# Down projection of two SwiGLU blocks per layer as Strassen products, with the weight-block sums moved from VectorE to GpSimd

## The chip, the cores and the metric

The kernel runs on one core of a Trainium2 chip. The metric is the device time of one execution in microseconds. TensorE multiplies, VectorE (DVE), ScalarE (ACT) and GpSimd (POOL) work elementwise, SyncE (SP) issues the loads and stores.

## What is computed

Two request groups (512 and 256 tokens, each with 16 meta tokens in front: 528 + 272 = 800 tokens) run through a trunk of two layers. Each layer has an FFN, a mixer (windowed attention and pooling in the first, a Fourier transform in the second) and another FFN, so that there are four FFNs, numbered 0 to 3:

```python
def swiglu(x, w_gate, w_up, w_down):
    return (jax.nn.silu(x @ w_gate) * (x @ w_up)) @ w_down
...
    for layer in range(DEPTH):
        h = h + 0.5 * swiglu(rms_norm(h, norm_ffn1[layer]), ...)
        ...
        h = h + 0.5 * swiglu(rms_norm(h, norm_ffn2[layer]), ...)
    return rms_norm(h, norm_final)[:, N_META:]
```

D_MODEL is 1024 (8 tiles of 128), D_FF is 2816 (22 tiles). All is float32.

## The kernel before

Everything lies transposed: features on the partitions, the 800 tokens on the free axis, cut into two halves of 392, 400 or 384 columns. Every float32 matmul is three matmuls of a rounded type: each operand is split into a high part (a rounding copy, on ScalarE) and a low part (operand minus high part, on VectorE), and high x high, high x low and low x high are added up in PSUM. So every weight block passes ScalarE (`weight_hi`, L691) and VectorE (`weight_lo`, L1040) first. A unit is such a block of up to 512 columns; units have six slots (`NS`), and a unit's slot is free when TensorE has used the unit six before it.

An FFN takes its 22 D_FF tiles in chunks of 5, 5, 6 and 6. For each tile, gate and up are one product of a 2 x 2 block matrix (weights A11 to A22, inputs B11 to B22), of which 20 tiles are computed by Strassen's scheme in seven products, in the order P1, P5, P6, P3, P7, P2, P4, twelve matmuls each (`product`, L1648 to L1650); the first two tiles of an FFN (`LEAD`) are plain (L1667). The weights of four of the seven are sums of blocks, S1, S2, S4, S3, made on VectorE (`weight_sum`, L1024 to L1032); the sum forms of the inputs are made once per FFN. The weight low of a unit overwrites its sum in place.

After a tile's products ScalarE copies partial results out of PSUM, VectorE adds the rest from PSUM (g2 at L1328 after P3, g1 at L1337 after P2, `up_first` at L1207 after P4, `up_second` at L1212 and L1214), scales by the norm, ScalarE applies SiLU, VectorE multiplies gate by up (L1221), ScalarE makes the high part of the product (L788) and VectorE the low part (`act_low`, L1227). At the end of a chunk the down projection runs over its tiles: for each of the 8 output tiles the chunk's tiles are accumulated in PSUM, both token halves (`token_halves`, L1571), and VectorE adds the result to h (`add_to_h`, L1190, L1196).

The order on each engine is that of the program text: `ffn` in the blocks of ScalarE, VectorE and TensorE walks the same tiles, and `weights_to(n)` in it makes the weight highs up to four units, the lows up to three units and the sums up to five units ahead of TensorE. Semaphores carry the dependences. SyncE loads a whole tile's weights (four quarters, 1 MB) into one of two buffers. After FFN 3 the final norm follows: squares, their sum (L1072), statistics by matmuls (L1600), variance (L1165), a power on GpSimd (L579), a diagonal (L1173), a broadcast by matmuls (L1610), a copy (L1183) and the scaling of h (L1552), then stores.

Of the kernel before, what the change touches and what calls it, by code (L numbers as in the profile page):

```python
# [8 lines left out]
P = 128  # L9
# [4 lines left out]
TH = T // 2  # L14
# [73 lines left out]
CHUNKS = (5, 5, 6, 6)  # L88
CHUNK_AT = (0, 5, 10, 16)
CMAX = max(CHUNKS)  # L90
# [16 lines left out]
FORM_AT = {"B11": 0, "B21": 1, "B22": 2, "T1": 3, "T2": 4, "T3": 5, "N4": 6, "B12": 6}  # L107
LEAD = 2
# [5 lines left out]
SUM_AHEAD, HI_AHEAD, LO_AHEAD = 5, 4, 3  # L114
RAW_COLS = 4 * QUARTER
N_IN = 10
N_TABLE = 4
FK = 9


@dataclass
class Unit:
# [3 lines left out]
    load: int  # L126
# [3 lines left out]

W_UNITS = []

LOADS = []
LAST_UNIT = {}
GU = [[0] * FF_TILES for _ in range(N_FFN)]
DN = [[[0] * KD for _ in CHUNKS] for _ in range(N_FFN)]
# [3 lines left out]
def plan_ffn(f):  # L140
    for c, n in enumerate(CHUNKS):
        for j in range(CHUNK_AT[c], CHUNK_AT[c] + n):
            GU[f][j] = len(W_UNITS)
            for kind in LEAD_OF[j] if j < LEAD else WEIGHT_OF:
                W_UNITS.append(Unit(kind, len(LOADS), QUARTER_AT.get(kind, 0), QUARTER))
            LOADS.append((("gate_up", f, j), RAW_COLS))
            LAST_UNIT[len(LOADS) - 1] = len(W_UNITS) - 1
        for m in range(KD):
            DN[f][c][m] = len(W_UNITS)
            at = (m % 2) * n * P  # L150
            for k in parts_of(n):
                W_UNITS.append(Unit("raw", len(LOADS), at, k * P))
                at += k * P
            if m % 2:
                LOADS.append((("down", f, c, m // 2), 2 * n * P))
                LAST_UNIT[len(LOADS) - 1] = len(W_UNITS) - 1

# [20 lines left out]
TABLE_LOAD = len(LOADS)  # L178
for _r in range(N_TABLE):
    LOADS.append((("tables", _r), 1408))  # L180
for _m in range(KD):
    WF.append(len(W_UNITS))
    W_UNITS.append(Unit("even", len(LOADS), 0, 4 * P))
    W_UNITS.append(Unit("raw", len(LOADS), 8 * P, P))
    W_UNITS.append(Unit("odd", len(LOADS), 0, 4 * P))
    LOADS.append((("w_fourier", _m), FK * P))
    LAST_UNIT[len(LOADS) - 1] = len(W_UNITS) - 1
plan_ffn(3)
N_UNITS = len(W_UNITS)
# [59 lines left out]
def build(nc, x, gains, sinks, ident_in, alibi_in, alibi_end_in, sink_end_in, edges_in, pool_w_in,  # L249
          tables, gate_up, down5, down6,  # L250
# [18 lines left out]
    def as32(ap):  # L269
# [4 lines left out]
    raw = [sb(f"raw{s}", [P, RAW_COLS]) for s in range(2)]  # L274
# [165 lines left out]
    def raw_cols(u):  # L440
        return raw[u.load % 2][:, u.at:u.at + u.cols]
# [1601 lines left out]
```

## Time and profile before

| | |
|---|---|
| median of 3 runs | 2498.39 us (2497.73 to 2498.93) |
| profiled execution | 2496.05 us, its span 2494.2 us |
| granted TensorE clock, mean | 0.992 |
| TensorE busy | 2447.4 us, 13732 matmuls |
| VectorE busy | 1614.8 us, 2814 instructions |
| ScalarE busy | 992.1 us, 1864 instructions |
| GpSimd busy | 80.2 us, 85 instructions |
| moved by DMA | 166.40 MB, mean 67 GB/s |

A matmul's recorded duration overlaps that of the next one, so the pace is read from how many start in a stretch. An operation of VectorE also starts a little before the record of the one ahead ends; what it costs in a row of others is the distance from start to start.

### The profile page before, as it was taken

How to read it: one execution, taken by the hardware profiler on the slowest of the kernel's cores; microseconds unless marked ns; L12 is line 12 of the kernel's file. 1: busy time of each engine (PE TensorE's matmuls, PEld its weight loads, DVE VectorE, ACT ScalarE, POOL GpSimd, SP SyncE). 2: the span in 40 equal slices, each digit the busy share in tenths (PEclk: the TensorE clock that was granted, in tenths of full speed). 3: DMA queues.
4: the chain of work that ended last, by engine and by line, in shares of the span. 5: the costliest groups of instructions: out<-in, count | busy, mean ns of one | idle time of the engine just before them, and what ended most of it. 6: DMA issues, size and time to landing. Idle time of an engine off the chain costs nothing.

```text
span 2494.2 us, 35149 instructions
## 1 busy us (share of the span) xinstructions
PE 2447.4 (98%) x13732; PEld 2406.7 (96%) x13732; DVE 1614.8 (65%) x2814; ACT 992.1 (40%) x1864; POOL 80.2 (3%) x85
## 2 busy tenths in 40 slices
PE   9999999999899999999999999999999999999997
PEld 8999999999489999999999999999999999999996
DVE  8665765753746756574767575756756876576574
ACT  6333433431744434342444342433443543343341
POOL 0000000005000000000000000000013000000000
PEclk9999999999999999999999999999999999999998
DMA  3211121221011111121121211111221221112121
GB/s 122 77 68 63 65 85 51 73 97 68 18 35 51 60 68 60 68 73 64 64 73 51 77 61 67 68 68 66 70 66 48 78 77 63 65 68 85 51 73 65
DMA packets 28819, 166.40 MB, mean 67 GB/s; under 512 B 3568, under 2 KB 3952, under 8 KB 16368
## 3 DMA queue, kind: packets, MB, share of 16 engines
q1 hardware_dynamic: 28656, 164.17, 18.8%
q8 instruction: 110, 1.80, 0.3%
q14 instruction: 53, 0.43, 0.1%
HBM read 160.88 MB, written 3.28 MB: 66 GB/s over the span
## 4 chain that ended last, share of the span: by engine, by line
PE 73%; issue 21%; DVE 4%; ACT 1%; DMA 0%; POOL 0%; POOLq 0%; DVEq 0%; SPq 0%; ACTq 0%
PE banks L1571 29%; PE banks L1650 12%; PE banks L1649 12%; PE banks L1648 12%; PE banks L1667 3%; PE banks L1564 2%; PE banks L1762 1%; ACT xf_hi L735 1%; DVE sum_sq_x L1072 1%; DVE xf_lo L1086 0%; DVE w_lo L1040 0%; PE banks L1740 0%; PE banks L1600 0%; PE banks L1728 0%; PE banks L1610 0%
## 5 line engine op out<-in xcount | busy, mean ns | idle before, releaser
L1649 PE MATMUL banks<-xf_lo,w_hi 128*128 128x400 f32 (+2 forms) x2240 | 766.9, 342 | 0.0
L1650 PE MATMUL banks<-xf_hi,w_lo 128*128 128x400 f32 (+2 forms) x2240 | 765.0, 342 | 0.0
L1648 PE MATMUL banks<-xf_hi,w_hi 128*128 128x400 f32 (+2 forms) x2240 | 764.2, 341 | 0.0
L691 ACT ACTIVATE w_hi<-raw 128x512 fp32r<-128x512 f32 (+3 forms) x572 | 314.6, 560 | 365.8 <-PE banks L1571 365.7
L1650 PEld LDWEIGHTS banks<-xf_hi,w_lo 128*128 128x128 f32 x2240 | 422.4, 189 | 0.0
L1649 PEld LDWEIGHTS banks<-xf_lo,w_hi 128*128 128x128 f32 x2240 | 420.4, 188 | 0.0
L1648 PEld LDWEIGHTS banks<-xf_hi,w_hi 128*128 128x128 f32 x2240 | 420.1, 188 | 0.0
L1571 PE MATMUL banks<-act_hi,w_lo 128*128 128x400 f32 (+2 forms) x1408 | 366.4, 341 | 0.0
L1571 PE MATMUL banks<-act_lo,w_hi 128*128 128x400 f32 (+2 forms) x1408 | 366.2, 341 | 0.0
L1571 PE MATMUL banks<-act_hi,w_hi 128*128 128x400 f32 (+2 forms) x1408 | 365.7, 341 | 0.0
L1040 DVE TENSOR_TENSOR w_lo<-raw,w_hi 128x512 fp32r<-128x512 f32 (+3 forms) x572 | 344.6, 617 | 19.5 <-ACT w_hi L691 19.4
L691 ACT ACTIVATE w_hi<-w_sum 128x512 fp32r<-128x512 f32 x336 | 209.9, 629 | 300.2 <-DVE w_sum L1032 117.8
L1571 PEld LDWEIGHTS banks<-act_hi,w_hi 128*128 128x128 f32 x1408 | 258.5, 188 | 0.0
L1571 PEld LDWEIGHTS banks<-act_hi,w_lo 128*128 128x128 f32 x1408 | 258.0, 188 | 0.0
L1571 PEld LDWEIGHTS banks<-act_lo,w_hi 128*128 128x128 f32 x1408 | 258.0, 188 | 0.0
L1040 DVE TENSOR_TENSOR w_lo<-w_sum,w_hi 128x512 fp32r<-128x512 f32 x336 | 230.7, 690 | 1.0 <-ACT w_hi L691 1.0
L1227 DVE TENSOR_TENSOR act_lo<-act,act_hi 128x800 fp32r<-128x800 f32 (+2 forms) x88 | 86.2, 979 | 172.9 <-ACT act_hi L788 172.9
L1196 DVE SCALAR_TENSOR_TENSOR h<-banks,h 128x392 f32<-128x392 f32 (+3 forms) x224 | 72.6, 384 | 133.1 <-PE banks L1571 133.1
L1190 DVE SCALAR_TENSOR_TENSOR h<-banks,h 128x800 f32<-128x800 f32 x64 | 63.4, 990 | 134.5 <-PE banks L1571 134.5
L843 ACT ACTIVATE g<-banks 128x400 f32<-128x400 f32 (+2 forms) x80 | 40.0, 500 | 205.8 <-PE banks L1650 205.8
L1024 DVE TENSOR_TENSOR w_sum<-raw 128x512 f32<-128x512 f32 x80 | 55.0, 687 | 81.4 <-PE banks L1571 50.5
L788 ACT ACTIVATE act_hi<-act 128x800 fp32r<-128x800 f32 (+2 forms) x88 | 75.3, 856 | 35.1 <-DVE act L1221 35.1
(188 smaller groups left out, 2610.0 us busy)
## 6 DMA issues: line engine op xcount, KB each, us to landing
raw<-gate_up_dram SPq DMA_DIRECT2D x86, 1024.0 KB, 4.8
raw<-down_dram SPq DMA_DIRECT2D x32, 768.0 KB, 4.2
raw<-down_dram SPq DMA_DIRECT2D x32, 640.0 KB, 3.9
raw<-w_in_dram SPq DMA_DIRECT2D x5, 1024.0 KB, 4.8
raw<-w_fourier_dram SPq DMA_DIRECT2D x8, 576.0 KB, 3.8
raw<-w_out_dram SPq DMA_DIRECT2D x4, 1024.0 KB, 4.7
h<-x_dram SPq DMA_DIRECT2D x8, 400.0 KB, 7.2
y_dram<-h SPq DMA_DIRECT2D x8, 400.0 KB, 2.5
```

The lines of the kernel that those rows point to most:

```text
L691: A.activation(w_hi[:, n % NS, 0:u.cols], source, ACT.Copy).then_inc(w_hi_done, 1)
L788: A.activation(act_hi[:, t, 0:W], act32[:, t, 0:W], ACT.Copy).then_inc(act_hi_done, 1)
L1024: ins = V.tensor_tensor(out, quarter(u, "A21"), quarter(u, "A22"), ALU.add)
L1040: V.tensor_tensor(w_lo[:, n % NS, 0:u.cols], source, as32(w_hi[:, n % NS, 0:u.cols]), ALU.subtract).then_inc(w_ready, 1)
L1190: return V.scalar_tensor_tensor(two(h[:, m, :]), slot(2 + m % 2), 0.5, two(h[:, m, :]), ALU.mult, ALU.add)
L1196: last = V.scalar_tensor_tensor(h[:, m, t:t + n], banks[:, 4 + 2 * (m % 2) + half, c:c + n], 0.5, h[:, m, t:t + n], ALU.mult, ALU.add)
L1227: V.tensor_tensor(act_lo[:, t, 0:W], act32[:, t, 0:W], as32(act_hi[:, t, 0:W]), ALU.subtract).then_inc(act_ready, 1)
L1571: ins = M.matmul(banks[:, bank + half, 0:cols], a, b[:, half * cols:(half + 1) * cols], start=first and j == 0, stop=last and j == 2)
L1648: M.matmul(out, a_hi, b_hi, start=fresh and k == 0, stop=False, skip_group_check=True)
L1649: M.matmul(out, a_hi, b_lo, start=False, stop=False, skip_group_check=True)
L1650: ins = M.matmul(out, a_lo, b_hi, start=False, stop=k == KP - 1, skip_group_check=True)
L1667: ins = M.matmul(banks[:, bank + half, 0:C], a_lo if p == 2 else a_hi, b, start=kind[2] == "1" and k == 0 and p == 0, stop=kind[2] == "2" ...
```

## The change

Of the 22 D_FF tiles, 16 now form four chunks of four; the last six stay one plain chunk. In a chunk of four the down projection is a Strassen product too. Its contraction is cut in even and odd tiles (two pairs k = 0, 1), its 8 output tiles in two groups of four (`GROUPS`), each two blocks of two (`mu`), its tokens in the two halves. Per group there are seven products of twelve matmuls (`down_group`). The forms of the activations (T1 = B12 - B11, T3 = B12 - B22, T2 = B22 - T1, N4 = B21 - T2) are made on VectorE (`act_sum`) and split as all operands are (`act_form_high`, `act_form_low`); the high and low parts of B22, T2 and T3 are made in one instruction each. For the first pair this is done while the second and third tile of the chunk run (`even`, `odd`), for the second pair during the fourth tile and at its end (`last`). Each product is added to h out of PSUM by VectorE (`down_adds`), before TensorE accumulates the next one onto the same bank.

All sums of weight blocks, of gate/up and of down, are made on GpSimd (`weight_sums`). Since the low part overwrites the sum, the low of S1 and S2 now waits for the sum made from it. Loads come by quarters into a ring of six (`plan_load`, `RING`). The last plain chunk of FFN 3 runs over the first token half and then over the second (`ending`), with the final norm of each half behind it.

```diff
-CHUNKS = (5, 5, 6, 6)
+CHUNKS = (4, 4, 4, 4, 6)
...
+RING = 6
...
+def plan_strassen(what):
+    of = {name: plan_load((*what, name), QUARTER) for name in ("A21", "A11", "A22", "A12")}
...
+        if c < PLAIN_CHUNK:
+            for g in range(GROUPS):
+                DS[f][c][g] = plan_strassen(("down", f, c, g))
...
 @block.sync
+        def load(n):
+            x = LOADS[n]
+            for before in x.over:
...
+                if before in LAST_UNIT:
+                    sp.wait_ge(w_ready, LAST_UNIT[before] + 1)
+                if before in LAST_SUM:
+                    sp.wait_ge(sum_made, LAST_SUM[before])
+            sp.dma_start(raw[:, x.at:x.at + x.cols], source(x.what)).then_inc(raw_full[x.place], 16)
...
 @block.gpsimd
+        def weight_sum(n):
+            u, out = W_UNITS[n], w_sum[:, n % NS, :]
+            if n >= NS:
+                pool.wait_ge(unit_done, n - NS + 1)
...
+            if u.kind == "S1":
+                ins = nc.gpsimd.tensor_tensor(out, quarter(u, "A21"), quarter(u, "A22"), ALU.add)
...
+            ins.then_inc(sum_made, 1)
...
 @block.vector
         def weight_lo(n):
             u = W_UNITS[n]
             dve.wait_ge(w_hi_done, n + 1)
+            if u.kind in ("S1", "S2"):
+                dve.wait_ge(sum_made, SUM_AT[n + 1])
...
         def weights_to(k, limit=N_UNITS):
             while made[0] <= min(k + LO_AHEAD, limit - 1):
-                while summed[0] <= min(made[0] - LO_AHEAD + SUM_AHEAD, limit - 1):
-                    if W_UNITS[summed[0]].kind[0] == "S":
-                        weight_sum(summed[0])
-                    summed[0] += 1
                 weight_lo(made[0])
                 made[0] += 1
...
+            def act_form_low(j, name):
...
+                forms = slice(at, at + 3) if name == "B22" else slice(at, at + 1)
+                V.tensor_tensor(act_lo[:, forms, k, 0:C], act32[:, forms, k, 0:C], as32(act_hi[:, forms, k, 0:C]),
+                                ALU.subtract).then_inc(act_ready, 1)
...
+            def down_adds(c, g, q):
+                d, (name, row, half) = down_at(f, c, g), DOWN_ADDS[q]
+                for mu in range(2):
...
+                    for _, c0, t, n in parts:
+                        last = V.scalar_tensor_tensor(h[:, m, t:t + n], banks[:, bank, c0:c0 + n], 0.5,
+                                                      h[:, m, t:t + n], ALU.mult, ALU.add)
+                    last.then_inc(strassen_added, 1)
...
                     V.tensor_tensor(g[:, C:W], banks[:, SUM53, 0:C], g[:, C:W], ALU.add).then_inc(g2_done, 1)
+                    if even:
+                        act_form_low(j - 1, "B11")
+                    if odd:
+                        act_sum(j - 1, J - 1, "T3")
+                        act_sum(j - 1, J - 1, "T2")
                     weights_to(n0 + 4)
...
+                    if odd:
+                        act_sum(j - 1, J - 1, "N4")
+                        act_form_low(j - 1, "T1")
                     weights_to(n0 + 5)
...
+                    if odd:
+                        act_form_low(j - 1, "B22")
                     weights_to(n0 + 6)
+                    if odd:
+                        act_form_low(j - 1, "B21")
+                        act_form_low(j - 1, "N4")
+                    if last and split:
+                        product_half(j, J, 1)
+                        act_sum(j, J, "T3")
+                        act_sum(j, J, "T2")
+                        act_form_low(j, "T1")
+                        up_first(j, J)
+                        product_half(j, J, 0)
+                        act_sum(j, J, "N4")
+                        act_form_low(j, "B22")
...
 @block.tensor
+            def down_group(c, g):
...
+                for q, name in enumerate(PRODUCTS):
+                    pe.wait_ge(w_ready, n0 + q + 1)
+                    form, fresh = FORM_OF[q], name in ("P1", "P5", "P2")
+                    for mu in range(2):
...
+                        elif not fresh:
+                            read = {"P6": "P1", "P3": "P5", "P7": "P6", "P4": "P7"}[name]
+                            pe.wait_ge(strassen_added, added_down(d, PRODUCTS.index(read), mu))
+                        out = banks[:, down_bank(d, DOWN_ADDS[q][0], mu), 0:C]
+                        for k in range(2):
+                            if g == 0 and mu == 0:
+                                part = "B22" if form in ("T2", "T3") else form
+                                pe.wait_ge(act_ready, act_at(f, c, k, part))
...
+                        ins.then_inc(unit_done if mu else down_part, 1)
```

Where instructions come to stand, at two places of VectorE's program in FFN 0; L numbers of the second and fourth list are those of the changed kernel.

VectorE in a gate/up tile that is not the last of its chunk, before, from the add of P3 (L1328) to the scaling of the next tile (L1309):

```order
L1328 TENSOR_TENSOR g<-banks,g 128x392 [waits copied,unit_done]
L1027 TENSOR_TENSOR w_sum<-w_sum,raw 128x512 [waits sum_made,raw_full1,unit_done]
L1040 TENSOR_TENSOR w_lo<-raw,w_hi 128x512 [waits w_hi_done]
L1030 TENSOR_TENSOR w_sum<-raw,w_sum 128x512 [waits sum_made,raw_full1,unit_done]
L1040 TENSOR_TENSOR w_lo<-w_sum,w_hi 128x512 [waits w_hi_done]
L1337 TENSOR_TENSOR g<-banks,g 128x392 [waits unit_done]
L1032 TENSOR_TENSOR w_sum<-raw 128x512 [waits raw_full1,unit_done]
L1040 TENSOR_TENSOR w_lo<-w_sum,w_hi 128x512 [waits w_hi_done]
L1207 TENSOR_TENSOR up<-banks,rstd 128x392 [waits unit_done]
L1309 TENSOR_TENSOR g<-g,rstd 128x784 [waits g2_done,g1_done]
```

Here the weight sums stand between the lows that they serve. The same stretch in the third tile of a chunk of four, changed (L1437 is `act_sum`, L1447 `act_form_low`, L1227 `weight_lo`):

```order
L1642 TENSOR_TENSOR g<-banks,g 128x392 [waits copied,unit_done]
L1437 TENSOR_TENSOR act<-act 128x392 [waits prod_done]
L1437 TENSOR_TENSOR act<-act 128x392 [waits act_summed,prod_done]
L1227 TENSOR_TENSOR w_lo<-raw,w_hi 128x512 [waits w_hi_done]
L1437 TENSOR_TENSOR act<-act 128x392 [waits act_summed,prod_done]
L1447 TENSOR_TENSOR act_lo<-act,act_hi 128x392 [waits act_summed,act_hi_done]
L1227 TENSOR_TENSOR w_lo<-w_sum,w_hi 128x512 [waits sum_made,w_hi_done]
L1659 TENSOR_TENSOR g<-banks,g 128x392 [waits unit_done]
L1447 TENSOR_TENSOR act_lo<-act,act_hi 128x3x392 [waits act_summed,act_hi_done]
L1227 TENSOR_TENSOR w_lo<-w_sum,w_hi 128x512 [waits sum_made,w_hi_done]
L1447 TENSOR_TENSOR act_lo<-act,act_hi 128x392 [waits act_summed,act_hi_done] x2
L1391 TENSOR_TENSOR up<-banks,rstd 128x392 [waits unit_done]
```

Three weight sums are gone from this stretch, and three sums and four low parts of activation forms, one of them triple, have come in.

VectorE at the end of a chunk before, from the add of P2 (L1337) to the low part of the last product, with which the down projection can go through:

```order
L1337 TENSOR_TENSOR g<-banks,g 128x392 [waits unit_done]
L1340 TENSOR_TENSOR g<-g,rstd 128x392 [waits g1_done]
L1040 TENSOR_TENSOR w_lo<-raw,w_hi 128x384 [waits w_hi_done]
L1207 TENSOR_TENSOR up<-banks,rstd 128x392 [waits unit_done]
L1221 TENSOR_TENSOR act<-up,g 128x784 [waits up2_scaled,up1_done,silu_done]
L1040 TENSOR_TENSOR w_lo<-raw,w_hi 128x256 [waits w_hi_done]
L1227 TENSOR_TENSOR act_lo<-act,act_hi 128x784 [waits act_hi_done]
```

One product and one low part close the chunk. And changed (L1423 is `product_half`, L1391 `up_first`, L1472 the add of P1 in `down_adds`):

```order
L1662 TENSOR_TENSOR g<-g,rstd 128x392 [waits g1_done]
L1227 TENSOR_TENSOR w_lo<-w_sum,w_hi 128x512 [waits sum_made,w_hi_done]
L1423 TENSOR_TENSOR act<-up,g 128x392 [waits up2_scaled,silu_half]
L1437 TENSOR_TENSOR act<-act 128x392 [waits prod_half]
L1437 TENSOR_TENSOR act<-act 128x392 [waits act_summed,prod_half]
L1447 TENSOR_TENSOR act_lo<-act,act_hi 128x392 [waits act_summed,act_hi_done]
L1391 TENSOR_TENSOR up<-banks,rstd 128x392 [waits unit_done]
L1423 TENSOR_TENSOR act<-up,g 128x392 [waits up1_done,silu_done]
L1437 TENSOR_TENSOR act<-act 128x392 [waits act_summed,prod_done]
L1447 TENSOR_TENSOR act_lo<-act,act_hi 128x3x392 [waits act_summed,act_hi_done]
L1472 SCALAR_TENSOR_TENSOR h<-banks,h 128x392 [waits down_part]
```

Where one product and one low part closed a chunk, nine operations now stand between the scaled gate and the first add to h; the product P5 reads the first of the low parts, P6 the second and needs the add as well.

## Rows read from the trace of the kernel before

**Rows 1.** The page, part 1: busy us, share of the span, instructions.

```profile
PE 2447.4 (98%) x13732; PEld 2406.7 (96%) x13732; DVE 1614.8 (65%) x2814; ACT 992.1 (40%) x1864; POOL 80.2 (3%) x85
```

**Rows 2.** Windows: us, busy (instructions) by engine, granted clock, DMA share, GB/s.

```profile
30.00:510.00 480.00, 478.63 (x2689) 477.65 (x2689) 327.74 (x588) 191.58 (x339) 2.01 (x1) 1.00 0.19 66
1230.00:1800.00 570.00, 570.00 (x3141) 569.39 (x3140) 375.50 (x581) 227.29 (x403) 2.02 (x1) 1.00 0.19 66
1980.00:2440.00 460.00, 459.94 (x2619) 459.61 (x2618) 310.23 (x537) 182.20 (x329) 0.00 (x0) 1.00 0.20 69
1394.00:1437.00 43.00, 43.00 (x239) 43.00 (x239) 19.41 (x31) 9.06 (x17) 0.00 (x0) 1.00 0.23 80
1379.00:1394.30 15.30, 15.30 (x86) 15.30 (x85) 11.37 (x20) 7.39 (x15) 0.00 (x0) 1.00 0.14 43
```

**Rows 3.** Timeline of VectorE, one tile of FFN 2: start us, us, line.

```profile
1378.71 0.57 DVE L1207 TENSOR_TENSOR up<-banks,rstd 128x400 f32<-128x400 f32 x1 [0.41 <-PE banks L1650]
1379.20 0.98 DVE L1309 TENSOR_TENSOR g<-g,rstd 128x800 f32<-128x800 f32 x1
1380.10 0.68 DVE L1040 TENSOR_TENSOR w_lo<-w_sum,w_hi 128x512 fp32r<-128x512 f32 x1
1380.70 0.57 DVE L1212 TENSOR_TENSOR up<-up,p 128x400 f32<-128x400 f32 x1
1381.30 0.58 DVE L1214 TENSOR_TENSOR up<-up,rstd 128x400 f32<-128x400 f32 x1
...
1394.01 0.57 DVE L1207 TENSOR_TENSOR up<-banks,rstd 128x400 f32<-128x400 f32 x1 [0.53 <-PE banks L1650]
```

**Rows 4.** Timeline of VectorE, then GpSimd, at the end of the program.

```profile
2471.59 1.09 DVE L1196 SCALAR_TENSOR_TENSOR h<-banks,h 128x384 f32<-128x384 f32 x3 [3.28 <-PE banks L1571]
...
2482.30 0.99 DVE L1183 COPY rstd<-banks 128x800 f32<-128x800 f32 x1 [3.12 <-PE banks L1610]
2483.33 7.79 DVE L1552 SCALAR_TENSOR_TENSOR h<-h,gain,rstd 128x800 f32<-128x800 f32 x8
...
2476.51 1.64 POOL L579 TENSOR_TENSOR rstd_tok<-var,minus_half 100x8 f32<-100x8 f32 x1 [503.59 <-DVE var L1165]
```

**Rows 5.** GpSimd's line L644 (ns min/median/max), then its timeline.

```profile
L644 POOL TENSOR_TENSOR w_sum<-raw x8: 1269/1286/1472, 1890.6 to 1937.9; 128x512 f32<-128x512 f32 x8
...
1909.23 1.28 POOL L644 TENSOR_TENSOR w_sum<-raw 128x512 f32<-128x512 f32 x1 [13.62 <-DMA raw<-w_fourier_dram]
1911.65 1.40 POOL L646 TENSOR_TENSOR w_sum<-raw 128x512 f32<-128x512 f32 x1 [1.14 <-PE banks L1564]
...
1926.80 1.75 POOL L646 TENSOR_TENSOR w_sum<-raw 128x512 f32<-128x512 f32 x1
```

**Rows 6.** Timeline of VectorE in the same stretch of the Fourier stage.

```profile
1904.52 0.28 DVE L1040 TENSOR_TENSOR w_lo<-raw,w_hi 128x128 fp32r<-128x128 f32 x1
...
1909.37 0.42 DVE L1531 TENSOR_TENSOR h<-banks,h 128x263 f32<-128x263 f32 x1
...
1911.82 1.39 DVE L1040 TENSOR_TENSOR w_lo<-raw,w_hi 128x128 fp32r<-128x128 f32 x1
...
1926.62 0.78 DVE L1040 TENSOR_TENSOR w_lo<-w_sum,w_hi 128x512 fp32r<-128x512 f32 x1
```

**Rows 7.** Groups of VectorE by form: count, busy us, mean ns.

```profile
L1196 DVE SCALAR_TENSOR_TENSOR h<-banks,h 128x392 f32<-128x392 f32 x32 | 18.1, 565 | 62.5 <-PE banks L1571 62.5
...
L1136 DVE TENSOR_TENSOR xf_lo<-xf,xf_hi 128x1600 fp32r<-128x1600 f32 x6 | 10.9, 1818 | 0.0
```

**Rows 8.** Windows, the first chunk of FFN 0.

```profile
45.00:55.00 10.00, 10.00 (x58) 10.00 (x57) 10.00 (x14) 6.12 (x9) 0.00 (x0) 1.00 0.00 1
```

**Rows 9.** TensorE's timeline in the Fourier stage, then the window behind it.

```profile
1904.75 0.42 PE L1564 MATMUL banks<-pd_hi,w_hi 128*128 128x404 f32 x1 [1.93 <-DVE w_lo L1040]
...
1905.00:1909.00 4.00, 4.00 (x16) 3.96 (x16) 1.81 (x4) 0.84 (x3) 0.00 (x0) 0.64 0.61 172
```

**Rows 10.** The page, part 6: DMA issues, KB each, us to landing.

```profile
raw<-gate_up_dram SPq DMA_DIRECT2D x86, 1024.0 KB, 4.8
```

More of the change, by code:

```diff
@@ L142, in plan_ffn @@
         for j in range(CHUNK_AT[c], CHUNK_AT[c] + n):
[L143 to L156, printed above, removed]
-def parts_of(n):
-    return (3, n - 3)
+            if j < LEAD:
+                GU[f][j] = len(W_UNITS)
+                for name in LEAD_OF[j]:
+                    plan_raw(("gate_up", f, j, name), QUARTER, name)
+            else:
+                GU[f][j] = plan_strassen(("gate_up", f, j))
+        if c < PLAIN_CHUNK:
+            for g in range(GROUPS):
+                DS[f][c][g] = plan_strassen(("down", f, c, g))
+    for step in range(len(DN[f])):
+        DN[f][step] = len(W_UNITS)
+        for part, k in enumerate(parts_of(CMAX)):
+            plan_raw(("rest", f, 2 * (step % KD) + part), k * P)
 def plan_square(name, first_units, blocks):
@@ L665, in _ @@
         power(norm_of("ffn2_1"))
-        power(norm_of("final"))
+        weight_sums(3)
+        for half in range(2):
+            pool.wait_ge(end_var, half + 1)
+            c = slice(4 * half, 4 * half + 4)
+            nc.gpsimd.tensor_tensor(rstd_tok[0:END_STAT, c], var[0:END_STAT, c], minus_half[0:END_STAT, c], ALU.pow)\
+                .then_inc(end_rstd, 1)
     @block.scalar
@@ L855, in ffn @@
                     A.activation(g[:, C:W], banks[:, acc, 0:C], ACT.Copy).then_inc(copied, 1)
-                    if not first:
+                    if not first and not split:
                         act_high(J - 1)
+                    if t % 2 and split:
+                        act_form_high(J - 1, "B11")
                     weights_to(n0 + 3)
@@ new lines, in end_scale @@
+            def end_scale(half, m):
+                i = norm_of("final")
+                dve.wait_ge(end_bcast, half + 1)
+                for part, c, t, n in token_parts(f):
+                    if part == half:
+                        last = V.scalar_tensor_tensor(h[:, m, t:t + n], h[:, m, t:t + n],
+                                                      gain[:, i * KD + m:i * KD + m + 1],
+                                                      banks[:, 2 + half, c:c + n], ALU.mult, ALU.mult)
+                last.then_inc(y_done, 1)
@@ L1319, in ffn @@
                     weights_to(n0 + 2)
-                    if not first:
+                    if not first and not split:
                         act_low(j - 1, J - 1)
+                    if even:
+                        act_sum(j - 1, J - 1, "T1")
                     weights_to(n0 + 3)
@@ L1547, in _ @@
         ffn(3, norm_of("ffn2_1"), norm_of("final"))
-        diagonal(norm_of("final"))
-        spread(norm_of("final"))
-        for m in range(KD):
-            i = norm_of("final")
-            V.scalar_tensor_tensor(h[:, m, :], h[:, m, :], gain[:, i * KD + m:i * KD + m + 1],
-                                   rstd[:, :], ALU.mult, ALU.mult).then_inc(y_done, 1)
     @block.tensor
```

667 lines of the change are left out of this document (481 added, 186 removed).

## The prediction

> **What bounds the kernel now.** I read the page first, then the windows by stage, then the timelines of VectorE and GpSimd. The page's busy shares say what the end hangs on: TensorE is busy for 98% of the span, VectorE for 65%, ScalarE for 40%, GpSimd for 3% [rows 1]. A mean hides stages, so the next view cuts the FFNs out: three long windows hold 2689, 3141 and 2619 matmuls in 480, 570 and 460 us at full clock, one per 0.1785, 0.1815 and 0.1756 us for 392, 400 and 384 columns, and the end of a chunk (43 us, 239 matmuls) runs at 0.180 with no wait in it [rows 2]. So matmuls saved are time saved, as long as the others keep up. How near the next engine is stands in one gate/up tile: VectorE starts the same line at 1378.71 and 1394.01, so a tile lasts 15.30 us, and VectorE is busy for 11.4 of them [rows 2, 3]. The same rows give what an operation costs it from start to start: 0.49 us for 400 columns, 0.90 for 800, 0.60 for a 512-column weight low, 0.1 more where an operation waits for the one before it.
>
> **Matmuls: -69 us.** In a chunk of four tiles the down projection took 8 x 4 x 3 x 2 = 192 matmuls and takes 2 groups x 7 products x 12 = 168. That is 96 fewer in each of four FFNs: 96 x (0.1785 + 0.1815 + 0.1815 + 0.1756) = 69 us.
>
> **Ending: -9 us.** Today 22.6 us lie between the last add to h (2471.59) and the end of the span (2494.2): add, square and sum over 800 columns, statistics, a power of 1.6 us, diagonal, broadcast, copy (2482.30), eight scalings (7.8 us) and 3 us of store [rows 4]. By halves the last stretch has about half the columns, no copy and no last sum: I make it 13.5 us; 11 if all of it halves, 16 if only add, square and scalings do. Weights of the last six tiles are now split twice; ScalarE and VectorE have 3.2 us for each step and some 2 us of work, so nothing is added.
>
> **VectorE against GpSimd.** The 320 sums of weight blocks leave VectorE (0.60 us each); 448 run on GpSimd, where the same operation takes 1.27 to 1.29 us when nothing is beside it [rows 5]. That would be free, as GpSimd idles, but for what the Fourier stage shows. While a GpSimd sum ran from 1911.65, VectorE's 128-column low that started at 1911.82 took 1.39 us; its twin with GpSimd idle took 0.28 [rows 5, 6]. It ended 0.15 us after the sum, so a sum holds VectorE for some 1.1 us. The reverse is there too: the GpSimd sum at 1926.80, issued during a VectorE low, took 1.75 us, and it got its turn as soon as that low was done. An add from PSUM (1909.37, 0.42 us) beside the sum of 1909.23 was not held. So operations with both inputs in SBUF exclude a GpSimd sum; those that read PSUM don't. The Trainium skill (SBUF — State Buffer, "Who interferes with whom") states this as an exclusive port held for the whole instruction, the later one fully blocked. By that a sum would hold VectorE for 1.28 us, not 1.1, the seven sums below would cost 1.3 us more per chunk, 21 us in all, and the time would be 2553 us. I go by the rows.
>
> A sum may start when the slot of its unit is free, that is at the end of the third to sixth product of the tile before, four per 15 us. Take a mean product of 2.15 us.
>
> *Third tile of a chunk.* VectorE's work up to the fourth product's end (8.6) is 5.8 us; it waits. After it come g2, T3, T2, a weight low, N4, T1 low, a weight low, g1, three low forms in one (1200 columns, 1.3 us by the rows of 800 and 1600 [rows 3, 7]), a weight low and two low forms: 7.1 us, thus 15.8 us in a tile of 15.05. Three sums fall into it: 0.7 (g2 reads PSUM meanwhile) + 1.1 + 1.0 = 2.8 us. VectorE enters the fourth tile 3.5 us late.
>
> *Fourth tile.* Up to g1 there are 10.1 us of work and four sums, 4.1 us: 17.7, where the sixth product ends at 13.0. From g1 to T1's low part are 3.75 us: 21.4. TensorE starts the down group at 15.5, and P5 needs T1 low for its second half at 18.2: a wait of 3.2 us. P5 is done at 23.0, but up_first, the half product, N4, the three low forms and the add of P1, which P6 waits for, take 3.4 us more: 24.8, a wait of 1.8. Weight lows that come late and ScalarE's copy behind a late SiLU add 0.75 before, later products of the first group 0.65 after. Sum 6.4 us per chunk. In the second group VectorE needs 1.6 to 2.2 us per product, below 2.15 on average, so it recovers. In the first chunk of an FFN VectorE is busy for 10.0 of 10 us already [rows 8], and in two FFNs a 1.7 us low form more falls into the third tile [rows 7]: 7.5 for two, 10 for two. All: 12 x 6.4 + 2 x 7.5 + 2 x 10 = **+112 us**.
>
> Bounds: 0.6 us per chunk if no sum ever meets an operation of two SBUF inputs (T1 low is then in time, and the add of P1 0.6 late): 10 us in all. Above, 10 us per chunk: 160. I take 6.4, since the rows of the fold stage show every such meeting paid for. A wait also touches TensorE's clock: after 1.93 us without work the granted clock was 0.64 from 1905 to 1909, which is 1.2 GHz for most of it, and 16 matmuls went where 22 fit, 1.1 us lost [rows 9]. Here the slow matmuls would be those of P5, whose delay the wait of P6 takes in; I add nothing, and 16 x 1.1 = 18 us to the upper bound.
>
> **Priced at nothing.** VectorE's lows of S1 and S2 now wait for the sum after theirs, with all of VectorE behind them; the later sum starts one product before it is asked for, so this wait is the holding already counted. Loads come by quarter into a ring of six: the sum that frees the place of A22 ends 0.9 us before a tile starts and the quarter is wanted 6.4 us into it; a load as long as today's of four quarters, 4.8 us [rows 10], still leaves 2.5. SyncE issues four loads where it issued one and waits at two of them; nothing else is in its queue until the stores. ScalarE does more weight units and forms, but was at 40%. GpSimd's powers come when no sum is due. The plain chunk's tiles lose an act_low's worth of sums from VectorE and gain 4.1 us of holding, 13.1 of 15 us. Adds of products to h (0.57 us for 392 columns [rows 7]) read PSUM and are in the 1.6 us above.
>
> **Sum.** Span 2494.2, and 1.85 around it: 2496.05. 2496 - 69 - 9 + 112 = 2530; the median of the runs shown is 2.3 above the profiled execution, so 2532 us. Turning point: 78 us over 16 chunks, 4.9 us per chunk. A measurement tells 0.2% (5 us) from no change.
>
> **Rivals.** *The holding falls into idle time, wholly.* For it: GpSimd's sums start at product ends, where VectorE also turns to PSUM. Against: rows 6. 0.6 per chunk gives 2496 - 78 + 10 + 2 = 2430. Chance 0.10. *In part, and the change wins.* If VectorE reaches T1's low part less than 3 us late rather than 4.7, because a sum or two in each late tile find it waiting, the stall is about 3 us per chunk, 4.5 in the first: 54 us, 2474. It decides at the start of P5 in the first down group. Chance 0.20. *VectorE becomes the bound throughout* (it never recovers in the down groups, and the clock falls at each wait): 10 us per chunk and 18: 2496 - 78 + 178 + 2 = 2598. Chance 0.06. *The ring starves:* a quarter waits for a sum that waits for VectorE; 1 us for each of 112 Strassen tiles and groups would be 112 us on top: 2644. Chance 0.04.
>
> **Chances.** My forecast has 0.60; with stalls of 4.5 to 8.5 us per chunk (and 9 us for the first chunks) it spans 2501 to 2565. Faster by over 0.2%: rivals one and two and 0.01 of the forecast, 0.31. Within 0.2%: the forecast's low edge, 0.05. Slower: the rest of it and the last two rivals, 0.64. The range leaves out the first rival (0.10) and the last two (0.10): 2450 to 2580.
>
> **What would show it.** Right: VectorE busy for over 80% and weight lows with a mean well above 0.69 us; GpSimd at some 25%; TensorE waiting for act_lo and for the adds to h once per chunk, 3 us and 2 us, the first chunk of each FFN longest; no wait in the plain chunk; the tail near 13 us. Wrong: no TensorE wait at P5 and weight lows at 0.69 us (the holding is hidden), waits spread over all gate/up tiles (VectorE bounds everywhere), or waits for loads.

## The result, and the profile after

| | before | changed |
|---|---|---|
| median | 2498.66 us (4 runs) | 2555.76 us (4 runs, 2552.59 to 2557.94) |
| profiled execution, its span | 2496.05, 2494.2 us | 2553.74, 2551.9 us |

The change makes the kernel slower: ratio 1.0225, 95% interval 1.0213 to 1.0237. Forecast were 2532 us, within 2450 to 2580, and slower with a chance of 0.64; the sum was 24 us short.

The page of the changed kernel, part 1, answers to [rows 1]:

```profile
PE 2432.4 (95%) x13364; PEld 2364.0 (93%) x13364; DVE 1996.2 (78%) x3216; ACT 1090.6 (43%) x2028; POOL 723.1 (28%) x534
```

GpSimd is at 28% (25 forecast), VectorE at 78% ("over 80" forecast). Windows of the changed kernel answer to [rows 2] (columns as there): the first down projection of FFN 1 (two groups, 168 matmuls), the four gate/up tiles behind it, the six of the plain chunk, and 4 us in the down group. TensorE's clock has two levels in these traces, 2.4 GHz (1.00) and 1.2 GHz (0.50); 0.57 is the lower one for most of the 4 us.

```profile
865.24:902.52 37.28, 32.69 (x169) 31.70 (x169) 35.40 (x58) 13.44 (x22) 10.67 (x8) 0.95 0.20 57
902.52:964.26 61.74, 61.46 (x337) 61.16 (x337) 48.20 (x62) 27.77 (x52) 22.97 (x16) 1.00 0.23 69
1199.63:1291.47 91.84, 91.84 (x505) 91.84 (x505) 67.86 (x90) 43.08 (x79) 28.21 (x20) 1.00 0.23 69
...
876.00:880.00 4.00, 4.00 (x16) 3.96 (x15) 4.00 (x9) 0.33 (x1) 1.61 (x1) 0.57 0.00 0
```

At the 0.1815 us per matmul of [rows 2] the 168 should take 30.5 us; they take 37.3. The four tiles take 61.74 where 61.22 is the same stretch without a wait (first experiment). So a chunk of four loses 6.8 + 0.5 = 7.3 us, and the plain chunk nothing. VectorE works for 35.4 of the 37.3 us. Where TensorE stands still, its timeline shows (start, us, and in brackets the idle time before and what ended it):

```profile
867.79 0.42 PE L2064 MATMUL banks<-act_hi,w_hi 128*128 128x400 f32 x1 [0.19 <-DVE g L1659]
...
871.05 0.45 PE L2064 MATMUL banks<-act_hi,w_hi 128*128 128x400 f32 x1 [2.49 <-DVE act_lo L1447]
...
874.87 0.42 PE L2064 MATMUL banks<-act_hi,w_hi 128*128 128x400 f32 x1 [1.92 <-issue]
```

The first row is P5's start, which waits for the add of P2 to the last gate (L1659), the second is P5 waiting for the low part of T1 (L1447), the third P6; "issue" names no releaser there, but VectorE's timeline has the add of P1 at 874.20 and P6's start follows it. The idle time counts from the end of a record that overlaps the next one; from start to start, with the slower first matmul behind it, the three cost 0.4, 2.75 and 2.15 us. TensorE's waits over the whole program:

```profile
PE banks L2064 <- DVE act_lo L1447: 39.4, 16, 2.5
PE banks L2064 <- issue: 20.4, 25, 2.0
...
PE banks L1905 <- DVE plain_lo_act L1453: 1.0, 1, 1.0
```

P5 waited once in each of the 16 chunks (columns: us in total, times, longest). VectorE and GpSimd in the last gate/up tile of the chunk, with the form sums and lows (L1437, L1447) and the scalings (L1651):

```profile
856.68 2.09 DVE L1412 TENSOR_TENSOR act<-up,g 128x800 f32<-128x800 f32 x1
...
859.30 1.66 DVE L1437 TENSOR_TENSOR act<-act 128x400 f32<-128x400 f32 x1
...
861.49 0.56 DVE L1642 TENSOR_TENSOR g<-banks,g 128x400 f32<-128x400 f32 x1
861.98 1.18 DVE L1447 TENSOR_TENSOR act_lo<-act,act_hi 128x400 fp32r<-128x400 f32 x1
863.08 0.68 DVE L1227 TENSOR_TENSOR w_lo<-raw,w_hi 128x512 fp32r<-128x512 f32 x1
863.68 1.67 DVE L1651 TENSOR_TENSOR g<-g,rstd 128x400 f32<-128x400 f32 x1
...
874.20 1.05 DVE L1472 SCALAR_TENSOR_TENSOR h<-banks,h 128x400 f32<-128x400 f32 x2
```

```profile
856.23 1.69 POOL L711 TENSOR_TENSOR w_sum<-raw 128x512 f32<-128x512 f32 x1 [7.07 <-PE banks L1993]
858.93 1.60 POOL L714 TENSOR_TENSOR w_sum<-w_sum,raw 128x512 f32<-128x512 f32 x1 [1.00 <-PE banks L1993]
861.11 1.61 POOL L717 TENSOR_TENSOR w_sum<-raw,w_sum 128x512 f32<-128x512 f32 x1 [0.58 <-PE banks L1993]
863.30 1.61 POOL L719 TENSOR_TENSOR w_sum<-raw 128x512 f32<-128x512 f32 x1 [0.58 <-PE banks L1993]
```

Each sum stretches the VectorE operation that meets it; the read of PSUM at 861.49 (0.56 us) keeps its length, and the hold falls on the low behind it. The sum itself takes 1.6 to 1.7 us, not 1.28 [rows 5], for it meets VectorE's operations too.

The end of the program, answering to [rows 4]:

```profile
2538.54 0.62 DVE L1550 SCALAR_TENSOR_TENSOR h<-banks,h 128x128 f32<-128x128 f32 x2
...
2544.31 5.29 DVE L1579 SCALAR_TENSOR_TENSOR h<-h,gain,banks 128x128 f32<-128x128 f32 x16 [1.74 <-PE banks L2029]
```

From the last add to the end of the span it is 13.4 us (22.6 before).

Where the 57.7 us of span come from, by the first and last matmuls of each stage: FFN 0 to 2 +19.7, +12.7 and +11.8, FFN 3 up to its last down projection +17.1, from there to the end of the program -5.4, the stages between and the head +1.8. With the 68.8 us of matmuls that are gone, TensorE lost 36.8 + 30.1 + 29.2 + 34.0 = 130 us in the FFNs, where the forecast had 112.

### The profile page after: what moved, and what is told of

It is laid out like the page before. It is cut to its first block, busy times and chain, and to the rows that moved or that the text cites. A ratio compares the mean times of both kernels' runs of the same rounds, so it can differ in the third digit from the quotient of the medians.

```text
span 2551.9 us, 36989 instructions
## 1 busy us (share of the span) xinstructions
PE 2432.4 (95%) x13364; PEld 2364.0 (93%) x13364; DVE 1996.2 (78%) x3216; ACT 1090.6 (43%) x2028; POOL 723.1 (28%) x534
## 4 chain that ended last, share of the span: by engine, by line
PE 72%; DVE 20%; issue 6%; ACT 1%; DMA 0%; POOL 0%; DVEq 0%; SPq 0%; POOLq 0%; ACTq 0%
PE banks L1912 12%; PE banks L1992 11%; PE banks L1993 11%; PE banks L1991 11%; PE banks L2064 6%; PE banks L2066 6%; PE banks L2065 6%; DVE w_lo L1227 4%; DVE act L1437 4%; PE banks L2010 3%; DVE act_lo L1447 3%; PE banks L1905 3%; DVE g L1651 1%; DVE act L1412 1%; PE banks L2193 1%
## 5 line engine op out<-in xcount | busy, mean ns | idle before, releaser
L1227 DVE TENSOR_TENSOR w_lo<-w_sum,w_hi 128x512 fp32r<-128x512 f32 x464 | 423.0, 918 | 3.1 <-POOL w_sum L717 2.5
L1227 DVE TENSOR_TENSOR w_lo<-raw,w_hi 128x512 fp32r<-128x512 f32 (+2 forms) x492 | 377.8, 775 | 46.8 <-ACT w_hi L834 46.1
L711 POOL TENSOR_TENSOR w_sum<-raw 128x512 f32<-128x512 f32 x112 | 153.3, 1368 | 903.1 <-PE banks L1993 560.7
L834 ACT ACTIVATE w_hi<-raw 128x512 fp32r<-128x512 f32 (+2 forms) x492 | 289.7, 600 | 129.5 <-PE banks L1912 72.4
L1472 DVE SCALAR_TENSOR_TENSOR h<-banks,h 128x400 f32<-128x400 f32 (+4 forms) x624 | 247.8, 443 | 16.6 <-PE banks L2066 16.4
L2064 PEld LDWEIGHTS banks<-act_hi,w_hi 128*128 128x128 f32 x896 | 177.3, 198 | 87.1 <-DVE act_lo L1447 44.6
L714 POOL TENSOR_TENSOR w_sum<-w_sum,raw 128x512 f32<-128x512 f32 x112 | 165.4, 1477 | 116.4 <-PE banks L1993 71.8
L717 POOL TENSOR_TENSOR w_sum<-raw,w_sum 128x512 f32<-128x512 f32 x112 | 167.5, 1495 | 93.6 <-PE banks L1993 50.7
L719 POOL TENSOR_TENSOR w_sum<-raw 128x512 f32<-128x512 f32 x112 | 156.2, 1394 | 82.7 <-PE banks L1993 47.7
L2066 PEld LDWEIGHTS banks<-act_hi,w_lo 128*128 128x128 f32 x896 | 177.3, 198 | 0.1
L1447 DVE TENSOR_TENSOR act_lo<-act,act_hi 128x400 fp32r<-128x400 f32 (+5 forms) x160 | 147.6, 930 | 3.3
```

The costliest lines, as they stand in the source:

```text
L717: ins = nc.gpsimd.tensor_tensor(out, quarter(u, "A12"), w_sum[:, (n - 1) % NS, :], ALU.subtract)
L834: A.activation(w_hi[:, n % NS, 0:u.cols], source, ACT.Copy).then_inc(w_hi_done, 1)
L1227: V.tensor_tensor(w_lo[:, n % NS, 0:u.cols], source, as32(w_hi[:, n % NS, 0:u.cols]), ALU.subtract).then_inc(w_ready, 1)
L1447: V.tensor_tensor(act_lo[:, forms, k, 0:C], act32[:, forms, k, 0:C], as32(act_hi[:, forms, k, 0:C]), ALU.subtract).then_inc(act_ready, 1)
L1472: last = V.scalar_tensor_tensor(h[:, m, t:t + n], banks[:, bank, c0:c0 + n], 0.5, h[:, m, t:t + n], ALU.mult, ALU.add)
L2064: M.matmul(out, a_hi, b_hi, start=fresh and k == 0, stop=False, skip_group_check=True)
```

## Experiments

**What GpSimd's reads cost.** Each sum becomes a fill of its place, with the same waits and signals.

```diff
 def weight_sum(n):
...
-            if u.kind == "S1":
-                ins = nc.gpsimd.tensor_tensor(out, quarter(u, "A21"), quarter(u, "A22"), ALU.add)
...
+            ins = nc.gpsimd.memset(out, 0.0)
             ins.then_inc(sum_made, 1)
```

> The changed kernel with GpSimd's 448 sums replaced by fills with zero: same place, same waits and signals, no inputs read. Left out: the sums of weight blocks, so four of seven products in gate/up and down multiply by zero. Theory A (GpSimd's reads hold VectorE, and the holds are what makes it late): the 1.0 to 1.1 us added to VectorE's operations at each sum go, VectorE reaches the add of P1 some 5 us earlier, and of the 7.5 us lost per chunk of four at most 1 is left; 2430 to 2455 us. Theory B (the forms alone overload VectorE at the end of a chunk, with or without holds): at least 5 us per chunk stay, 2515 us or more. Were a fill to hold VectorE as a sum does, VectorE's operations would show it and the run would tell nothing.

2453.75 us, ratio to the kernel before 0.9818 (0.9803 to 0.9833). This kernel leaves out the sums themselves. The same places of VectorE, and GpSimd beside them:

```profile
825.02 0.98 DVE L1405 TENSOR_TENSOR act<-up,g 128x800 f32<-128x800 f32 x1
...
826.52 0.57 DVE L1430 TENSOR_TENSOR act<-act 128x400 f32<-128x400 f32 x1
...
829.38 0.57 DVE L1440 TENSOR_TENSOR act_lo<-act,act_hi 128x400 fp32r<-128x400 f32 x1
...
830.47 0.57 DVE L1644 TENSOR_TENSOR g<-g,rstd 128x400 f32<-128x400 f32 x1
```

```profile
826.73 0.53 POOL L712 MEMSET w_sum<- 128x512 f32 x1 [8.22 <-PE banks L1986]
```

A fill, which reads nothing, holds nothing. That is also what the Trainium skill states ("SBUF — State Buffer", section "Who interferes with whom"): two inputs from SBUF contend with a GpSimd operation that reads SBUF, not with one that only writes. Row by row, the four sums had held VectorE for 2.09 - 0.98 = 1.11, 1.66 - 0.57 = 1.09, 1.18 - 0.57 = 0.61 and 1.67 - 0.57 = 1.10 us. The loss per chunk falls from 7.3 to 1.6 us, one wait before P6, and behind P6 there is none:

```profile
835.25:867.40 32.15, 30.73 (x170) 30.37 (x170) 28.12 (x51) 11.33 (x18) 4.22 (x8) 1.00 0.23 67
867.40:928.62 61.22, 61.22 (x337) 61.22 (x337) 40.95 (x68) 29.35 (x55) 8.44 (x16) 1.00 0.24 69
```

Theory A holds, though more is left of the loss than the 1 us it allowed. But a fill is also done 1.1 us sooner than a sum, and that could be the gain. So three fills, one after the other:

```diff
+            for _ in range(2):
+                then(nc.gpsimd.memset(out, 0.0))
             ins = nc.gpsimd.memset(out, 0.0)
```

> As e1_no_read (the sums of weight blocks are left out, GpSimd fills with zero), but three fills one after the other for each sum, so that GpSimd needs about the 1.6 us that a sum took. Theory A (the two reads of a sum hold VectorE): as fast as e1_no_read, 2454 to 2460 us, though every sum comes as late as in the changed kernel. Rival (it was not the hold, but that a sum comes 1.1 us later to ScalarE's high and VectorE's low): back near the changed kernel, 2530 us or more.

```profile
827.45 1.11 POOL L713 MEMSET w_sum<- 128x512 f32 x2 [7.05 <-PE banks L1988]
828.62 0.53 POOL L714 MEMSET w_sum<- 128x512 f32 x1
```

GpSimd now needs 1.7 us, and the time is 2453.71 us, as before to 0.1 us. It is the reads, not the lateness: the sums on GpSimd cost 2555.8 - 2453.7 = 102 us.

**The sums back on VectorE.** `weight_sum` moves to VectorE's block, with `SUM_AHEAD` 5, as in the kernel before:

```diff
         def weights_to(k, limit=N_UNITS):
             while made[0] <= min(k + LO_AHEAD, limit - 1):
+                while summed[0] <= min(made[0] - LO_AHEAD + SUM_AHEAD, limit - 1):
+                    if summed[0] in SUM_AT:
+                        weight_sum(summed[0])
+                    summed[0] += 1
                 weight_lo(made[0])
```

> The changed kernel with all sums back on VectorE, up to five units ahead as in the kernel before (0.60 us each), GpSimd idle in the FFNs. Theory A with the price of the prediction (1.1 us held for each sum): the last two tiles of a chunk save 7 x 0.5 = 3.5 us of VectorE, the loss per chunk falls from 7.5 to about 4 us, 2500 us. Rival (most sums on GpSimd fall into VectorE's idle time or beside its reads of PSUM, only some five of them cost anything): the saving is 0 to 1.5 us per chunk, 2530 to 2556 us. Second rival (a sum in VectorE's program makes all behind it wait for the slot of its unit): slower than 2556.

2499.32 us, ratio 1.0001 (0.9991 to 1.0010), as theory A has it: 46 us more than without sums, 56 less than on GpSimd. Two of the four down projections of FFN 1:

```profile
849.34:884.66 35.32, 32.62 (x169) 31.92 (x169) 33.80 (x62) 11.85 (x19) 0.00 (x0) 0.95 0.20 60
945.89:979.88 33.99, 31.21 (x169) 30.23 (x169) 33.47 (x62) 11.75 (x19) 0.00 (x0) 1.00 0.22 63
```

In FFN 1 3.5 us per chunk remain, and 1.3 more in the chunks where the clock fell behind the waits.

**GpSimd's sums where VectorE has slack.** The kernel before, with `weight_sum` moved to GpSimd and the wait for the next sum added to the lows of S1 and S2 (as in the diff of the change), nothing else.

> The kernel before with only its 320 weight sums moved to GpSimd, the rest as it was. If a hold costs time only where VectorE has no slack, this is within 0.3% of the kernel before (2491 to 2506 us): a tile there has 11.4 of 15.3 us of VectorE, loses 2.4 of sums and gains at most 4.4 of holds. If holds delay TensorE wherever they fall (rival), each of the 80 tiles loses some 0.5 us or more: 2540 us.

2502.99 us, ratio 1.0020 (1.0010 to 1.0029). A chunk of six in FFN 2:

```profile
1557.40:1649.20 91.80, 91.80 (x506) 91.80 (x505) 66.73 (x87) 42.86 (x77) 28.51 (x21) 1.00 0.18 64
```

TensorE never waits here, nor in any other Strassen tile or down projection, though the holds are there, as in this low of 1.78 us beside a sum (0.68 us without one):

```profile
1615.53 1.78 DVE L1052 TENSOR_TENSOR w_lo<-w_sum,w_hi 128x512 fp32r<-128x512 f32 x1
```

```profile
1615.43 1.32 POOL L604 TENSOR_TENSOR w_sum<-raw,w_sum 128x512 f32<-128x512 f32 x1 [0.38 <-PE banks L1658]
```

The 5 us are the leading plain tiles of FFN 0 and FFN 3 (from 40.8 to 43.2 us, and from 40.6 to 43.7 us), where the first sums meet the work on the input forms. So a hold alone costs nothing where VectorE has slack.

**The clock.** In the changed kernel the 1.2 GHz stretches outside the last 20 us grew from 24 to 109 us, and the mean clock fell from 0.992 to 0.977. TensorE gets work in the two waits:

```diff
+            def filler(d, w, C, count):
+                out = banks[:, down_bank(d + 1, "A", 0), 0:C]
+                for _ in range(count):
+                    M.matmul(out, w[0], act_hi[:, ACT_AT["B11"], 0, 0:C], start=True, stop=True)
...
+                            if g == 0 and mu == 0 and name == "P6":
+                                filler(d, weights(n0 + q, 0), C, FILL[1])
...
+                            if g == 0 and mu == 0 and (name, k) == ("P5", 1):
+                                filler(d, weights(n0 + q, 0), C, FILL[0])
```

> The changed kernel with TensorE kept at work in the two waits of each chunk's first down group: 13 extra matmuls ahead of the second half of P5, 10 ahead of P6, into a bank that the other group starts afresh (the result is the same). Theory A (the slow clock after the two waits is a loss of its own): the 1.2 GHz stretches at the 16 chunk ends, 1.7 us lost in each 3.4 us stretch, vanish, and the time falls by about 27 us to 2529. Theory C (the slow clock costs nothing, since TensorE would else wait for VectorE's adds to h a product later, as it does in the first chunk of FFN 0, where the clock never fell and the group took as long): same time within 6 us, and the stretches at 1.2 GHz are replaced by waits ahead of P3 and P7.

2553.77 us, ratio 1.0217 (1.0202 to 1.0232). The same stretch as the first window above, then the first down projection of FFN 0:

```profile
864.32:901.62 37.30, 35.85 (x193) 34.21 (x192) 36.22 (x58) 13.43 (x22) 10.72 (x8) 1.00 0.19 57
86.74:123.89 37.15, 35.46 (x193) 33.68 (x192) 36.67 (x84) 13.34 (x22) 10.31 (x8) 1.00 0.19 58
```

The clock stays at 2.4 GHz and the group lasts as long as before: theory C. The waits that replace the slow matmuls stand ahead of P7 (0.9 us) and P4 (0.5), not of P3, as was expected. VectorE's work sets the pace behind P6 as well, so slow matmuls there only take the place of these waits.

**Another order at the end of a chunk**, sums on VectorE. The lows of T1 and T2 of the second pair no longer overwrite their sums, so they needn't wait for T2 and N4:

```diff
+    (_, late_lo) = scope([("before_late", [P, WL + 2 * XF + 2 * AC], f32), ("late_lo", [P, 2, TH], f32r)])
...
                     if last and split:
+                        act_form_low(j, "T1")
                         product_half(j, J, 1)
-                        act_sum(j, J, "T3")
                         act_sum(j, J, "T2")
-                        act_form_low(j, "T1")
-                        up_first(j, J)
-                        product_half(j, J, 0)
-                        act_sum(j, J, "N4")
-                        act_form_low(j, "B22")
+                        act_sum(j, J, "T3")
+                        act_form_low(j, "T2")
...
+                            if g == 0 and q == 2:
+                                up_first(last_tile, J)
+                                product_half(last_tile, J, 0)
```

> All sums on VectorE, as e2_sums_vector, and another order at the end of a chunk: the low parts of T1 and T2 of the last pair go to the free gate buffer instead of over their own sums, so T1's low comes before the half product and T2's right behind it; the adds of P1 and P5 then come before up_first, the other half product, N4 and the low of B21. Theory A (what is left in e2_sums_vector, 3.5 us per chunk, is the order of VectorE's work ahead of P5 and P6): 2.6 us of work leave the way to P6, T1's low is in time, some 1 us per chunk is left, 2460 us. Rival (VectorE has too much work there in any order, and the wait moves to P3, P7 or P2): at least 2.5 us per chunk are left, 2483 us or more.

2493.75 us, ratio 0.9979 (0.9969 to 0.9988). The rival wins: in FFN 1 a chunk loses 3.6 us, as before, now spread over P6, P3, P7 and P4 of the first group. VectorE in that stretch:

```profile
863.11 1.05 DVE L1477 SCALAR_TENSOR_TENSOR h<-banks,h 128x400 f32<-128x400 f32 x2
864.07 0.68 DVE L1210 TENSOR_TENSOR w_sum<-raw,w_sum 128x512 f32<-128x512 f32 x1
864.67 0.69 DVE L1222 TENSOR_TENSOR w_lo<-w_sum,w_hi 128x512 fp32r<-128x512 f32 x1
865.27 1.05 DVE L1477 SCALAR_TENSOR_TENSOR h<-banks,h 128x400 f32<-128x400 f32 x2
```

From add to add it is 2.16 us, TensorE's own pace for twelve matmuls: what VectorE is late by it stays late by. What the new order gained over the sums on VectorE is the clock: its waits are shorter, and no down projection has a stretch at 1.2 GHz. At full clock a down projection of FFN 1 takes 34.0 to 34.1 us in it, and 33.99 in the order before.

**The same order with the sums on GpSimd**: the diff above, on the changed kernel.

> The changed kernel, sums on GpSimd, with the order of e5_early_lows. Theory A (holds and order add up, as VectorE works without a break from the third tile to the down group): the same 2.6 us per chunk go as in e5_early_lows, 7.5 to about 5 us, 2514 us, slower than the kernel before. Rival (the holds cost only through the old order): within 10 us of e5_early_lows.

2534.20 us, ratio 1.0145 (1.0128 to 1.0162): 22 us better than the changed kernel, where A had 42, and 40 us above the same order with the sums on VectorE, where the rival had at most 10. Neither theory has the time: the order mends half of what A expected, and the holds stay.

**Sums by place.** GpSimd makes those that fall into the down groups, VectorE the rest; each has a semaphore of its own.

```diff
-            GU[f][j] = plan_strassen(("gate_up", f, j))
+            GU[f][j] = plan_strassen(("gate_up", f, j), j == CHUNK_AT[c])
...
-                DS[f][c][g] = plan_strassen(("down", f, c, g))
+                DS[f][c][g] = plan_strassen(("down", f, c, g), g == 1)
```

> e5_early_lows with the sums divided by where VectorE works at that moment: GpSimd makes those that fall into the down groups (the sums of the second down group, and those of the first tile of the next chunk), VectorE all others. In the down groups VectorE's adds to h read PSUM, so they are not held; a product there costs VectorE an add of 0.96, a sum of 0.60 and a low of 0.60 us, as much as the 2.18 us of TensorE. Theory A (a hold costs nothing beside reads of PSUM and some of it beside the lows, so that taking the sum away lets VectorE catch up): 1.5 to 2.3 us of the 3.5 us per chunk that e5_early_lows still loses go, 2457 to 2470 us, faster than both kernels. Rival (each sum there holds the low behind it by 1.1 us, more than the 0.60 us it saves): 2494 us or slower.

2484.98 us, ratio 0.9941 (0.9924 to 0.9958): faster than both kernels, but 9 us better than the same order with all sums on VectorE, where A had some 30. GpSimd and VectorE in the down group:

```profile
858.96 1.31 POOL L728 TENSOR_TENSOR w_sum<-raw,w_sum 128x512 f32<-128x512 f32 x1 [1.78 <-PE banks L2114]
```

```profile
858.81 1.05 DVE L1514 SCALAR_TENSOR_TENSOR h<-banks,h 128x400 f32<-128x400 f32 x2
859.78 1.04 DVE L1259 TENSOR_TENSOR w_lo<-raw,w_hi 128x512 fp32r<-128x512 f32 x1
860.74 0.56 DVE L1489 TENSOR_TENSOR act_lo<-act,act_hi 128x400 fp32r<-128x400 f32 x1
```

The sum of 1.31 us runs beside two adds (0.97 us) that read PSUM, and only its rest falls on the low: 1.04 instead of 0.68, 0.36 us held. Against the 0.60 us that the sum takes on VectorE little is saved, hence the small gain. Theory A's mechanism is there, its size was wrong.

Not tried: a down projection one tile later, so that its forms fall into the next chunk's first tile, where VectorE has slack. It may remove most of what is left.

## Why the prediction was right, and where it fell short

**Matmuls, -69 us: right.** 13364 matmuls instead of 13732: 96 fewer in each FFN, at the old pace, and 16 more in the statistics of the two halves.

**Ending, -9 us: its tail right, its front missed.** The tail is 13.4 us (forecast 13.5). But from the first matmul of the last down projection to the last add it is 54.4 us instead of 50.6: by halves TensorE needs the last tile's low part after half as many matmuls, and waits 1.0 us for it (the last of the rows of waits above), and statistics and broadcast of the first half now stand between the matmuls and take 1.3 and 0.7 us there. In all -5.4 us.

**Price of a sum: right.** 1.1 us was forecast from one row [rows 6], and 1.11, 1.09 and 1.10 were measured, 0.61 where a read of PSUM took the first part. The rows show what sets it: each held operation ends as if it had begun 0.13 to 0.14 us before the sum's record ends (857.92 - 0.13 + 0.98 = 858.77 for the first), so it loses what is left of the sum when its own turn comes, and that is 1.1 us where the sum got in just ahead of it. The Trainium skill ("SBUF — State Buffer", section "Who interferes with whom") has the later operation fully blocked until the other is done, and these rows agree with it. The 1.28 us that the prediction worked out from it would take an operation that begins together with the sum. That a sum of 1.28 us each came to 2553 us, near the measured time, is luck: the hold is 1.1, and the missing 24 us lay elsewhere. Its exclusion of sums and operations of two SBUF inputs, and that operations with one SBUF input, such as the adds from PSUM, go free, the runs confirm.

**VectorE's lateness, +112 us: the mechanism right, the size 18 us short.** Against 6.4 us per chunk, 7.3 were lost in FFN 1:

| per chunk | forecast | measured |
|---|---|---|
| before P5 | 0.75 | 0.9 (last tile 0.5, P5's start 0.4) |
| P5 for the low of T1 | 3.2 | 2.75 |
| P6 for the add of P1 | 1.8 | 2.15 |
| later products | 0.65 | 1.5 |

The term that was most too small is the last, "later products of the first group 0.65 after". The forecast counted seven sums in the last two tiles of a chunk and none in its first down group. But the sums for the second group are made there, and two of the four meet a low part almost from its start. In the first chunk of FFN 0, where the clock stayed at 2.4 GHz, VectorE, GpSimd and TensorE's waits ahead of P7 and P4 are:

```profile
99.12 1.53 DVE L1447 TENSOR_TENSOR act_lo<-act,act_hi 128x392 fp32r<-128x392 f32 x1
...
104.53 1.65 DVE L1227 TENSOR_TENSOR w_lo<-raw,w_hi 128x512 fp32r<-128x512 f32 x1
```

```profile
98.93 1.30 POOL L711 TENSOR_TENSOR w_sum<-raw 128x512 f32<-128x512 f32 x1 [12.37 <-PE banks L2066]
...
104.35 1.29 POOL L717 TENSOR_TENSOR w_sum<-raw,w_sum 128x512 f32<-128x512 f32 x1 [1.83 <-PE banks L2066]
```

```profile
101.89 0.42 PE L2064 MATMUL banks<-act_hi,w_hi 128*128 128x392 f32 x1 [0.74 <-DVE w_lo L1227]
...
106.83 0.42 PE L2064 MATMUL banks<-act_hi,w_hi 128*128 128x392 f32 x1 [0.42 <-issue]
```

The two lows took 0.56 and 0.68 us with the fills, so they are held for 0.97 us each; the adds of P6 and P7, for which P7 and P4 wait, stand behind them. With the fills, and the same forms still to do, nothing waits behind P6.

By cause, most of the miss lies elsewhere. Without any hold the forecast had 0.6 us per chunk, and the fills show 1.6. VectorE's way there from the add of P2 to the first add of P1:

```profile
833.32 0.57 DVE L1652 TENSOR_TENSOR g<-banks,g 128x400 f32<-128x400 f32 x1
...
840.56 1.05 DVE L1465 SCALAR_TENSOR_TENSOR h<-banks,h 128x400 f32<-128x400 f32 x2
```

The first of these two adds ends at 841.12, 7.8 us behind 833.32, where 3.75 + 3.4 were counted; that is 0.65 us of the 1.0, and where the rest lies is not shown. The holds cost 7.3 - 1.6 = 5.7 us per chunk, where the forecast had 6.4 - 0.6 = 5.8; they fell on other products than it said.

In FFN 1 and FFN 2 this makes 6 of the 18 us. The other 12 are in FFN 0 and FFN 3. There "10 for two" was too little for the first chunk: the plain tiles ahead lose 3.1 and 2.3 us, the two Strassen tiles behind them 2.5, the down projection 7, some 12 in all; and their other chunks lose 7.4 to 8 us on average. In FFN 1 the first chunk loses 7.3, where 7.5 was forecast. In the second groups there is no wait, as forecast.

**Clock, nothing added: right, for a wider reason than the one given.** The forecast took the slow matmuls to be P5's, covered by P6's wait. So it was in eleven of the 16 chunks, where P6 waited 0.8 to 1.9 us instead of 2.1. In the four of FFN 1 they stood behind that wait (window 876 to 880 above: ten matmuls at 0.33 us, 1.5 us lost) and took the place of the waits of the products after it; the fillers show that. In the first chunk of FFN 0 the clock did not fall, and its down projection, 37.15 us, was as long as the next two, 37.2 and 37.35.

**The rivals.** Holding hidden, wholly or in part: refuted by the fills. They are also what the first rival describes, a kernel without holds, and took 2454 us where it had 2430, mostly for the 1.0 us per chunk that it had too low. VectorE the bound throughout: no, in FFN 1 the first three tiles of a chunk of four and the plain chunk run without a wait. The ring: GpSimd's sums waited for matmuls, not for loads, and a quarter lands in 3.3 us. Lows were to take well above 0.69 us; their mean is 0.84.

## What to carry to other kernels

Work moved to an idle engine is not free if the busy one shares something with it: time the two engines' operations beside each other in the trace, by where their inputs lie, before counting on the move. An offload costs what it holds at the place where the busy engine is late, and nothing where it has slack, so divide it by place. And before mending a slow clock or an order, see which engine works without a break behind the wait: if its work sets the pace, the loss only moves.

## What the runs showed of the hardware that was not expected

- A meeting costs both sides: VectorE's operation 1.1 us, and the sum of 1.28 us lasted 1.6 to 1.7 us itself. Where VectorE's adds that read PSUM took its first part it lasted 1.28 to 1.34 us, and VectorE lost 0.1 to 0.4 us.
- In the chunk shown, TensorE's stretch at 1.2 GHz did not begin with the waits but behind them, when it was at work again (the second wait ended at 874.87, the window from 876 shows 0.57). Such stretches cost next to nothing in the changed kernel and 1.3 us a chunk with the sums on VectorE (33.99 against 35.32 us for two down projections of FFN 1), depending on whether VectorE was late behind them.
- A sum can also be the one that is held. In the kernel before with its sums moved to GpSimd, the one below lasted 5.20 us. Beside it VectorE ran four operations of two SBUF inputs in a row, which kept their lengths (0.97, 0.68, 1.78 and 0.96 us), and the sum ended 1.23 us after VectorE had turned to one that reads PSUM (at 53.64).

```profile
49.67 5.20 POOL L606 TENSOR_TENSOR w_sum<-raw 128x512 f32<-128x512 f32 x1 [4.37 <-PE banks L1675]
```
